# Last feed-forward: the down product as seven block products, with the tokens on the partitions

### Which function is being tuned?

```python
D_MODEL, SEQ, D_FF_2 = 1024, 512, 2816
def rms_norm(x, g):
    return x * lax.rsqrt(jnp.mean(x * x, axis=-1, keepdims=True) + 1e-6) * g
def swiglu(x, w_gate, w_up, w_down):
    return (jax.nn.silu(x @ w_gate) * (x @ w_up)) @ w_down
...
h = h + 0.5 * swiglu(rms_norm(h, ffn2_norm), ffn2_w_gate, ffn2_w_up, ffn2_w_down)
return rms_norm(h, final_norm)
```

### What was edited?

Only the last feed-forward (f == 2) is changed. Its units are grouped in four rounds of 3, 3, 3 and 2. Its down product has the hidden tile as the stationary operand and 512 weight columns as the moving one, so that its result has tokens on the partitions, and is itself made of seven block products over hidden, token and output halves. VectorE makes four sums of each hidden pair (`mix_first`, `mix_second`) and their low part; GpSimd's DMAs add two of the weight sums, VectorE makes dT2 and dT4. Products accumulate in PSUM, and VectorE adds each to a block of x by `take_product`; TensorE's next product in the same bank waits for that. x is turned in place by TensorE and ScalarE in units 1 and 2. The last norm's row sums come from ScalarE's accumulating Square, and the output is scaled and written from there.

```diff
+ROUNDS2 = [(0, 3), (3, 6), (6, 9), (9, KU)]
...
+        def items_of(r):
+
+            if len(parts_of(r)) == 1:
+                return [(name, 2, r, 0) for name in ("dB11", "dT1", "dB21", "dT2", "dT3", "dB22", "dT4")]
+            return [(name, 2, r, part) for name, part in (
+                ("dB11", 0), ("dT1", 0), ("dB21", 0), ("dB11", 1), ("dB21", 1), ("dT1", 1), ("dT2", 0), ("dT2", 1),
+                ("dT3", 0), ("dT3", 1), ("dB22", 0), ("dB22", 1), ("dT4", 0), ("dT4", 1))]
...
+            def down2(r):
+
+                units = units_of(r, 2)
+                n = len(units)
+                banks = {}
+
+                def piece(kind, name, q, p, t, first):
+                    slot, at = in_ring[ring[name, 2, r, p // 2]][1], slice(T * (p % 2), T * (p % 2) + T)
+                    a_hi, a_lo = hidden_tile(p, q, t)
+                    o = psum[:, banks[kind, t], :]
+                    pe.matmul(o, a_hi, ring_hi[slot][:, at], start=first, stop=False, skip_group_check=True)
+                    pe.matmul(o, a_hi, ring_lo[slot][:, at], start=False, stop=False, skip_group_check=True)
+                    return pe.matmul(o, a_lo, ring_hi[slot][:, at], start=False, stop=True, skip_group_check=True)
+
+                for name, kind, q, ready in (("dB11", "Y", D_A11, (prod_low[0], pair_count[2, units[-2]])),
+                                             ("dT1", "Z", D_N1, (mix_low, mix_count[units[-2]])),
+                                             ("dB21", "X", D_A12, (prod_low[0], pair_count[2, units[-2]]))):
+                    await_item((name, 2, r, 0))
+                    pe.wait_ge(*ready)
+                    for t in range(2):
+                        banks[kind, t] = take((kind, "down", r, t))
+                    for p in range(n - 1):
+                        for t in range(2):
+                            last = piece(kind, name, q, p, t, p == 0)
+                    if (name, 2, r, 0) in prod:
+                        last.then_inc(f_prod, 1)
+                p = n - 1
+                for name, kind, q, ready in (("dB11", "Y", D_A11, (prod_low[0], pair_count[2, units[-1]])),
+                                             ("dB21", "X", D_A12, (prod_low[0], pair_count[2, units[-1]])),
+                                             ("dT1", "Z", D_N1, (mix_low, mix_count[units[-1]]))):
+                    await_item((name, 2, r, p // 2))
+                    pe.wait_ge(*ready)
+                    for t in range(2):
+                        piece(kind, name, q, p, t, False).then_inc(f_prod, 1)
+                pe.wait_ge(prod_low[1], pair_count[2, units[-1]])
+                for name, kind, q, after in (("dT2", "Y", D_R2, "Y1"), ("dT3", "Y", D_R3, "Y2"), ("dB22", "Z", D_N4, "Z1"),
+                                             ("dT4", "Y", D_A22, "Y3")):
+                    for t in range(2):
+                        pe.wait_ge(*taken(r, after, t))
+                        for p in range(n):
+                            if t == 0 and p % 2 == 0:
+                                await_item((name, 2, r, p // 2))
+                            last = piece(kind, name, q, p, t, False)
+                        last.then_inc(f_prod, 1)
...
+            def turn_x(gs):
+
+                for g in gs:
+                    b = take(("turned", g))
+                    for k in range(KQ):
+                        last = pe.transpose(psum[:, b, P * k:P * k + P], x[:, KQ * (g % 2) + k, P * (g // 2):P * (g // 2) + P],
+                                            ident[:, :])
+                    last.then_inc(filled[b], 1)
...
+                if f == 2 and u in (1, 2):
+                    turn_x(range(4 * u - 4, 4 * u - 2))
...
-            last_half(0, 0)
-            last_half(0, 1)
-            last_turn(0, range(KD - 1))
-            last_turn(1, range(KD - 1))
-            last_half(1, 0)
-            last_sums(0)
-            last_turn(0, [KD - 1])
-            last_turn(1, [KD - 1])
-            last_turn(2, range(4))
-            last_half(1, 1)
-            last_turn(2, range(4, KD - 1))
-            last_turn(3, range(KD - 1))
-            last_sums(1)
-            last_turn(2, [KD - 1])
-            last_turn(3, [KD - 1])
...
+            def fetch_down2(key, w_down):
+
+                name, _, r, part = key
+                pairs = pairs_of(r, part)
+                u0 = ROUNDS2[r][0] + pairs[0]
+                row, col = {"dB11": (0, 0), "dT1": (0, 1), "dT3": (0, 1), "dB22": (1, 1), "dB21": (1, 0)}[name]
+                rows_ = w_down.rearrange("(u e p) n -> e p u n", e=2, p=P)[row]
+                sp.wait_ge(f_ready, ring[raw_free[key]] + 1)
+                sp.dma_start(raw_tile(key).rearrange("p (k n) -> p k n", n=T),
+                             rows_[:, u0:u0 + len(pairs), T * col:T * col + T]).then_inc(landed[key][0], 16)
 
...
+            def row_square(n, i, half):
+
+                act.wait_ge(*taken(len(ROUNDS2) - 1, (("X", "Z2"), ("Y4", "Y3"))[i // 2][half], i % 2))
+                if n >= 4:
+                    act.wait_ge(squared, SQUARES["down2"] + n - 3)
+                act.activation(junks[n % 4].rearrange("p (k n) -> p k n", n=P), x_block(i, half), ACT.Square,
+                               accum_out=row_sums[:, i, half:half + 1]).then_inc(squared, 1)
+
+            def last_rows():
+
+                order = [(0, 0), (1, 0), (2, 1), (3, 1), (0, 1), (1, 1), (2, 0), (3, 0)]
+                for n, (i, half) in enumerate(order):
+                    row_square(n, i, half)
+                    if n >= 4:
+                        act.wait_ge(both_summed, 3 + i)
+                        act.activation(rcol[:, i:i + 1], ms2[:, i:i + 1], ACT.Sqrt, bias=eps, scale=1.0 / D).then_inc(root2, 1)
+                    if n >= 5:
+                        early_out(n - 5)
+                early_out(TT - 1)
+
+            def early_out(i):
+
+                act.wait_ge(cols_set, 6 + i)
+                act.wait_ge(o_final, i + 1)
+                half = i // 2
+                act.activation(out_block(i, half), out_block(i, half), ACT.Identity, scale=rcol[:, 4 + i:5 + i])\
+                   .then_inc(tok_set[0], 1)
...
+                if key[0] in ("dT1", "dT2"):
+                    other = ("dB22" if key[0] == "dT1" else "dB21", *key[1:])
+                    dve.wait_ge(*landed[other])
+                    dve.wait_ge(f_ready, r + 1)
+                    dve.tensor_tensor(raw_, raw_, raw_tile(other), ALU.add).then_inc(f_added, 1)
...
+            def mix_first(u):
+
+                m = pair_count[2, u]
+                for h in range(2):
+                    dve.wait_ge(prod_set[h], m)
+                dve.tensor_tensor(mix_part[:, M_N1, :], c22[:, TQ:T], c22[:, 0:TQ], ALU.subtract).then_inc(dve_step, 1)
+                dve.tensor_tensor(mix_part[:, M_R3, :], c12[:, 0:TQ], c22[:, 0:TQ], ALU.subtract).then_inc(dve_step, 1)
+                steps.n += 2
+
+            def mix_second(u):
+
+                dve.wait_ge(dve_step, steps.now())
+                done(dve.scalar_tensor_tensor(out=mix_part[:, M_R2, :], in0=mix_part[:, M_N1, :], scalar=-1.0, in1=c12[:, 0:TQ],
+                                              op0=ALU.mult, op1=ALU.subtract))
+                dve.scalar_tensor_tensor(out=mix_part[:, M_N4, :], in0=mix_part[:, M_R2, :], scalar=-1.0, in1=c12[:, TQ:T],
+                                         op0=ALU.mult, op1=ALU.subtract).then_inc(mix_set, 1)
+
+            def mix_to_low(u, j):
+
+                dve.wait_ge(mix_high, MIX0 + u + 1)
+                high_, lows = hidden_mix(j)
+                for at, low_ in lows:
+                    dve.tensor_tensor(low_, mix_part[:, at, :], high_[:, at, :].bitcast(F32), ALU.subtract).then_inc(mix_low, 1)
+
             def unit(f, u, r, scale_cols, scales):
...
+            BLOCK_OF = {"Y1": (0, 0, 1), "X": (0, 0, 1), "Y2": (0, 1, -1), "Z2": (0, 1, -1), "Y3": (1, 1, -1),
+                        "Z1": (1, 1, -1), "Y4": (1, 0, 1)}
+            PREVIOUS = {"X": ("Y1", 0), "Z2": ("Y2", 0), "Y3": ("Z1", 0), "Y1": ("X", 1), "Y2": ("Z2", 1), "Z1": ("Y3", 1),
+                        "Y4": ("Y4", 1)}
+
+            def take_product(r, y_):
+
+                for t in range(2):
+                    dve.wait_ge(f_prod, prod[y_, 2, r, t])
+                    before_, back = PREVIOUS[y_]
+                    if r >= back:
+                        dve.wait_ge(*taken(r - back, before_, t))
+                    g, half, sign = BLOCK_OF[y_]
+                    i = 2 * g + t
+                    block_ = x_block(i, half)
+                    b = bank[y_[0], "down", r, t]
+                    col = (8 if sign > 0 else 12) + i
+                    dve.scalar_tensor_tensor(out=block_, in0=psum[:, b, :].rearrange("p (k n) -> p k n", n=P),
+                                             scalar=rcol[:, col:col + 1], in1=block_, op0=ALU.mult, op1=ALU.add).then_inc(x_part, 1)
+
+            def down2(r):
+
+                if r == 0:
```

(189 more changed lines are left out.)

228 lines of the change are left out of this document (133 added, 95 removed).

### What did one profiled run look like?

How to read it: one execution, slowest core, us unless ns; L and a number is a source line. 1 busy time by engine, 2 the same in 40 slices (tenths; PEclk the granted TensorE clock), 3 DMA queues, 4 the chain that set the end, 5 groups by cost and what they waited for, 6 DMA issues and landing times.

```text
span 1668.3 us, 26112 instructions
## 1 busy us (share of the span) xinstructions
PE 1635.4 (98%) x10227; PEld 1429.6 (86%) x10227; DVE 1117.7 (67%) x1679; ACT 781.5 (47%) x1306; POOL 191.6 (11%) x192
## 2 busy tenths in 40 slices
PE   7999999999999999999999999999998999999998
PEld 5777688888989989989899887777886899998997
DVE  4888866456757677867768537765554787586773
ACT  3565644223525575525345434655443554353553
POOL 0110210012022011010110231011000200101102
PEclk9999999999999999999999999999999999999999
DMA  9733137356388578464764156221336865537721
GB/s 335 242 128 126 39 102 226 104 158 167 99 216 209 146 165 199 130 148 124 196 164 124 38 155 128 69 73 51 96 93 175 214 155 150 144 80 199 178 85 51
DMA packets 288573, 237.04 MB, mean 142 GB/s; under 512 B 16827, under 2 KB 272759, under 8 KB 288439
## 3 DMA queue, kind: packets, MB, share of 16 engines
q1 hardware_dynamic: 251376, 186.41, 36.0%
q0 software_dynamic: 36720, 48.89, 16.4%
q10 hardware_dynamic: 360, 0.13, 0.0%
HBM read 226.22 MB, written 6.36 MB: 139 GB/s over the span
## 4 chain that ended last, share of the span: by engine, by line
PE 55%; DVE 3%; DMA 1%; ACT 1%; SPq 1%; issue 1%; DVEq 0%; ACTq 0%
PE psum L736 9%; PE psum L737 9%; PE psum L738 9%; PE psum L1085 8%; PE psum L1088 8%; PE psum L1087 8%; PE psum L1185 1%; PE psum L1220 1%; DMA w_raw<-in_w_out 1%; PE psum L1241 1%; DVE w_lo L2056 0%; SPq L1449 0%; DMA swapped<-qb 0%; DVE ring_lo L2297 0%; PE psum L1294 0%
## 5 line engine op out<-in xcount | busy, mean ns | idle before, releaser
L2297 DVE TENSOR_TENSOR ring_lo<-part_raw,ring_hi 128x1024 fp32r<-128x1024 f32 (+1 forms) x291 | 348.9, 1200 | 165.1 <-ACT ring_hi L1686 164.2
L1686 ACT ACTIVATE ring_hi<-part_raw 128x1024 fp32r<-128x1024 f32 (+1 forms) x291 | 300.4, 1037 | 312.6 <-PE psum L738 211.7
L1085 PE MATMUL psum<-h_hi,ring_hi 128*128 128x256 f32 x928 | 262.9, 283 | 1.5 <-ACT sq L1807 1.5
L1088 PE MATMUL psum<-h_hi,ring_lo 128*128 128x256 f32 x928 | 262.6, 283 | 0.0
L1087 PE MATMUL psum<-h_lo,ring_hi 128*128 128x256 f32 x928 | 262.6, 283 | 0.0
L736 PE MATMUL psum<-hid_hi,ring_hi 128*128 128x512 f32 (+1 forms) x536 | 207.3, 387 | 0.5 <-DVE x_res L2572 0.5
L737 PE MATMUL psum<-hid_lo,ring_hi 128*128 128x512 f32 (+1 forms) x536 | 206.9, 386 | 0.0
L738 PE MATMUL psum<-hid_hi,ring_lo 128*128 128x512 f32 (+1 forms) x536 | 206.8, 386 | 0.0
L1085 PE MATMUL psum<-n_hi,ring_hi 128*128 128x256 f32 x696 | 197.6, 284 | 2.2 <-DVE n_lo L2540 1.5
L1087 PE MATMUL psum<-n_lo,ring_hi 128*128 128x256 f32 x696 | 197.0, 283 | 0.0
L1088 PE MATMUL psum<-n_hi,ring_lo 128*128 128x256 f32 x696 | 196.9, 283 | 0.0
(11 more groups left out here) (345 smaller groups left out, 2820.0 us busy)
## 6 DMA issues: line engine op xcount, KB each, us to landing
part_raw<-in_ffn_w_up SPq DMA_DIRECT2D x66, 512.0 KB, 4.9
part_raw<-in_w_gate_up SPq DMA_DIRECT2D x51, 512.0 KB, 5.8
w_raw<-in_w_in SPq DMA_DIRECT2D x50, 512.0 KB, 3.6
part_raw<-in_ffn_w_gate SPq DMA_DIRECT2D x44, 512.0 KB, 6.7
part_raw<-in_ffn_w_down SPq DMA_DIRECT2D x32, 512.0 KB, 4.9
part_raw<-in_ffn_w_gate POOLq DMA_DIRECT2D x22, 512.0 KB, 8.0
part_raw<-in_ffn_w_up POOLq DMA_DIRECT2D x22, 512.0 KB, 10.7
sq<-in_w_ada SPq DMA_DIRECT2D x20, 512.0 KB, 5.1
```

Of the source, the lines that this page charges most:

```text
L1085: pe.matmul(o, a_hi, b_hi, start=fresh, stop=False, skip_group_check=True)
L1088: last = pe.matmul(o, a_lo, b_hi, start=False, stop=True, skip_group_check=True)
L1686: act.activation(ring_hi[slot][:, 0:n], pool_raw[s_][b][:, 0:n], ACT.Identity).then_inc(f_high, 1)
L2297: dve.tensor_tensor(ring_lo[slot][:, 0:n], raw_[:, 0:n], ring_hi[slot][:, 0:n].bitcast(F32), ALU.subtract).then_inc(f_ready, 1)
```

### How fast was the old version?

| | |
|---|---|
| median of three runs | 1666.93 us (1665.83 to 1667.02) |
| the profiled execution: time, span | 1670.18 us, 1668.3 us |
| PE (TensorE matmul) busy | 1635.4 us, 98% |
| DVE (VectorE) busy | 1117.7 us, 67% |
| ACT (ScalarE) busy | 781.5 us, 47% |
| POOL (GpSimd) busy | 191.6 us, 11% |
| granted TensorE clock, mean | 0.995 |

### What did the forecast say?

TensorE was taken to set the time where the change acts, with VectorE nearly full. 15 us saved minus 1 for the end minus 9 of waits left about 5 us: 1662 us, range 1651 to 1674.

### What happened to the run time?

The edit cost 1.6% of the run time.

The changed kernel takes 1692.38 us (1690.14 to 1693.25, four runs) where the kernel before took 1666.38 us (1664.87 to 1667.02, four runs): a ratio of 1.0155, 95% interval 1.0138 to 1.0173, so 26 us slower. The profiled execution took 1690.14 us, its span is 1687.9 us.

A forecast was written before the change was run, and what follows sets the result against it.

The forecast's parts named there:

- the matmuls saved: Last feed-forward's down product: 462 matmuls instead of 528, 66 fewer, saving 15.0 us of TensorE time, nearly all on the path.
- the amount of VectorE's new work: Last feed-forward's units and down rounds: new sums, low parts, weight lowering and additions to x, about 70 us more on VectorE.
- what that work costs: Down rounds: TensorE waits for VectorE's additions, 2 to 3 us in each of four rounds, about 9 us.
- VectorE at 94%: Units of the last feed-forward: about 2.7 us more on some 16 us of a 20 us unit, VectorE busy about 94%.
- the way to the other side: Down rounds: late weight sums hold up VectorE, 6 us a round, 24 us, about 1677 us; slower by over 0.2%: 0.27.
- no difference: Last feed-forward: 32 transposes of the result go and 32 of x come, so no change in time.
- the longer chain of the last norm: End of the kernel: from last product through addition to x, square, root, reciprocal and scaling, 1 us more allowed.

### Why the forecast of 1662 us was wrong

**The main cause.** In the rounds of the down product TensorE now has less to do than VectorE (105 us of matmuls, 118 us of busy time), and waits for it: 12.9 us for the addition of one product to x, which must be done before TensorE goes on with the next product in the same bank, 6.9 us for weights that VectorE has not yet split, and some 3.5 us more. From start to start these waits make 25 us, and 9 us more pass at half clock: 34.5 us in four rounds, against the 15 us of matmuls saved. At the additions two chains of about equal length end: VectorE's queue, and a weight sum that is loaded and then added to by a DMA. With VectorE's new sums and additions cut to 8 columns the kernel took 1.0097 times the time of before, with that DMA left out 1.0149, and with both left out 0.9989, against 1.0155 for the change itself: only both together take the loss away, and then the three longer rounds last 28.6 to 29.2 us, of which TensorE's matmuls alone are 28.6.

**Right: the matmuls saved.** The forecast took 66 matmuls of 0.227 us off the path, 15.0 us. At that pace 462, some 105 us, stand in the rounds after, where 528, some 120 us, stood before.

**Right: the amount of VectorE's new work.** The forecast said 70 us; the page shows 66 us more.

**Wrong: what that work costs.** This is the step that failed. The forecast had one term for it, "2 to 3 us of such waits in each of four rounds, about 9 us", for TensorE's waits for the additions to x. Those came to 12.9 us, 3.2 us a round, so this term was not far off. But the waits for VectorE's other results, the split weights and the hidden tile, had no term, nor had the half clock, and with them it was 34.5 us, 8.6 us a round. The forecast set the work against a unit of 20 us and a stage of 350 us, and found VectorE at 94%. What counts is one stretch: from the end of the last unit to the addition of the second product. In the second round that stretch runs from 1471.3 to 1494.9 us. TensorE has 24 tile products in it, 24 times 0.68, 16.3 us. VectorE comes into it some 3 us behind (it scales the gate at 1474.3, though TensorE had gone on from that product at 1471.3), works through the hidden tile, its four sums, weight lowerings, weight sums and additions until 1494.9, and is busy 21.8 of these 23.6 us, with waits of 0.8 and 0.4 us in the last 15. Over all four rounds VectorE is busy 118.1 of 139.6 us, 85%: a mean that looks like room. The Trainium skill, "Perfetto Trace Analysis", section "Identifying the Most-Contended Engine", takes the occupancy of VectorE as a fair measure of how near it is to its limit; the 85% of these rounds hide a stretch in which it had hardly any room (92%), so the measurement says to read that share by stretch.

**Missing: the half clock.** Behind five of the waits of the rounds, of 2.4 to 4.9 us, the granted clock stood at 0.50 for about 3.4 us, in which a matmul took 0.43 us instead of 0.23. That is 9.2 us in the rounds, a third on top of the waits, and the sum had no term for it.

**Half right: the way to the other side.** The forecast named late weight sums that hold up VectorE, 6 us a round and 1677 us. The transfer was there (2.8 us of loading and 7.6 us of accumulating in the second round), and the chain of waits names it. But VectorE waited only 0.1 to 0.4 us for it in a round, since its own queue ended as late; with the accumulating DMA left out the kernel was not clearly faster (1.0149 against 1.0155). With VectorE's work cut instead, VectorE waited 5.3 us for the transfer in the second round. That the 24 us of this way are near the 25 us of waits is chance: they were put down to the transfer alone.

**Wrong: "no difference" from turning x instead of the result.** The forecast set the 32 transposes that come against the 32 that go, and allowed 1 us for the longer chain of the last norm. The units grew by 5.7 us: 32 transposes at about 0.11 us (3.5 us), the rest short waits. The end, from the last round on, got 2.8 us shorter, but 2.9 us of matmuls of the last tile had left it: the longer chain of the last norm took back all that the result's transposes had cost there. So the sum of the stage is 15.0 us saved against 25.3 of waits, 9.2 at half clock and 5.7 in the units, 25 us slower.

**What stays open.** With both chains taken away the kernel is level with the one before, not 15 us ahead: the units' 5.7 us and 6.8 us in the last round are left, where a wait of 3.3 us for an addition to x and one of 1.2 us for the hidden tile remain. Why the accumulating DMA of 256 KB takes 7.1 to 7.6 us, when the plain load of as much just ahead of it took 2.8 to 2.9, was not tried; the next unit's loads start beside it. How the rest of VectorE's cost divides between the hidden tile's sums and the additions to x, and whether three rounds instead of four would lose less, was not tried either.

### What carries over to other kernels?

When a change gives TensorE less work and another engine more, do the sum for the stretch between two hand-overs, not for the stage: count what the other engine has in its queue from the last input to the result that TensorE waits for, and compare it with what TensorE can do meanwhile. When a chain of waits names a transfer, look at how long the engine behind it really idled: 0.4 us of idling means that a second chain ends 0.4 us earlier, and taking the first away gives no more than that. Here it took removing each alone and then both together to see that there were two.

### What did the runs show of the hardware?

In the second round of the changed kernel two waits of TensorE of 2.6 us were each followed by some 3.4 us at a granted clock of 0.50. In the third round one of 2.6 us was, and one of 2.5 us was not; in the first round one of 2.9 us was not, and the slow steps there came to some 0.4 us. So the same wait does not always cost the same. The kernel before took 1670.6 and 1670.1 us on the chips of the experiments and 1666.4 us on the first, so times of different chips were compared only as ratios.
